# Mixer stage of a streaming encoder layer: query and gate blocks in one series, late adaLN blocks joined in fours, masks added on VectorE, adaLN weights in quarter-wide tiles

### Which function is being tuned?

```python
def _adaln(c, w_ada, b_ada):                       # w_ada: 2048 x 12288
    h = jax.nn.silu(c) @ w_ada + b_ada
    return jnp.split(h[:, None, :], 6, axis=-1)
def _block(x, c, fox_fn, band_fn, w_ada, b_ada, norm_mix, norm_ffn, w_in, b_forget,
           w_branch_fox, w_branch_band, w_out, w_query, sub_keys, expert_u, expert_v):
    sh1, sc1, g1, sh2, sc2, g2 = _adaln(c, w_ada, b_ada)
    xm = _rmsnorm(x, norm_mix) * (1 + sc1) + sh1
    fq, fk, fv, logf, bq, bk, bv, ga, gb = _mixer_inputs(xm, w_in, b_forget)   # xm @ w_in, split
    ya, fox_state = fox_fn(fq, fk, fv, logf)       # 8 heads, mask, decay from the cumulated logf
    yb, band_state = band_fn(bq, bk, bv)           # 8 heads, mask and a bias by relative position
    merged = jax.nn.sigmoid(ga) * (ya @ w_branch_fox) + jax.nn.sigmoid(gb) * (yb @ w_branch_band)
    x = x + g1 * (merged @ w_out)
    xf = _rmsnorm(x, norm_ffn) * (1 + sc2) + sh2
    x = x + g2 * _peer(xf, w_query, sub_keys, expert_u, expert_v)
    return x, fox_state + band_state
```

### What was edited?

Late adaLN blocks are no longer spread over the tokens: after each four blocks, four products with 32 columns each sum the partition groups into four quadrants of one bank, VectorE adds a bias that was loaded into SBUF, and two rows are stored for each block; the tail reads these rows back with a broadcast over the tokens. An adaLN tile now holds four chunks of 128 rows by 256 columns instead of two by 512, and gives four products, one for each partition group. Query and gate blocks become one series of 12 blocks ("wide") in bank 7, whose tiles are put between the two halves of each key/value product, as are the adaLN tiles; the last six of the first key/value parts, the forget gate and the first query tiles are interleaved too. The mask (and the band bias, into which GpSimd adds the mask beforehand) is added by VectorE in the operation that also finds the row's extreme; ScalarE's exponential then reads SBUF instead of PSUM.

```diff
-        self.rows = [c.sb(f"ada_rows{b}", [P, WIDE]) for b in range(2)]
+        self.rows = [c.sb(f"ada_rows{b}", [P, WIDE]) for b in range(NBLK)]
         self.features = c.sb("ada_features", [P, ADA_FIRST * 4, 2])
-        self.staged = c.sb("ada_staged", [OWN, WIDE])
-        self.dram = c.nc.dram_tensor("ada_tokens", [ADA_BLOCKS - ADA_FIRST, OWN, WIDE], F32, kind="Internal").ap()
+        self.late = c.sb("ada_late", [P, WIDE])
+        self.dram = c.nc.dram_tensor("ada_pairs", [LATE_GROUPS, 2, D], F32, kind="Internal").ap()
...
-        for kk in range(KPT):
-            chunk = i * KPT + kk
-            q = chunk % 4
-            mm = pe.matmul(bank[q * QUAD:(q + 1) * QUAD, :], self.cond_act[:, chunk, :], w[:, kk * WIDE:(kk + 1) * WIDE],
-                           start=(chunk < 4), stop=(chunk >= DC - 4), skip_group_check=True)
+        half, step = divmod(i, DC // 4)
+        at = slice(half * NARROW, (half + 1) * NARROW)
+        for q in range(4):
+            mm = pe.matmul(bank[q * QUAD:(q + 1) * QUAD, at], self.cond_act[:, step * 4 + q, :], w[:, q * NARROW:(q + 1) * NARROW],
+                           start=(step == 0), stop=(step == DC // 4 - 1), skip_group_check=True)
         mm.then_inc(self.ws.whole_used, 1)
...
-        if n >= 2:
-            dve.wait_ge(*self.c.full_at[self.turned_slot[n - 2]])
-        dve.tensor_copy(self.rows[n % 2][:], self.c.bank(4 + n % 2)).then_inc(self.rows_ready, 1)
+        before = n - NBLK
+        if before >= ADA_FIRST:
+            dve.wait_ge(*self.c.full_at[self.joined_slot[(before - ADA_FIRST) // NBLK]])
+        elif before >= 0:
+            dve.wait_ge(*self.c.full_at[self.turned_slot[before]])
+        dve.tensor_copy(self.rows[n % NBLK][:], self.c.bank(4 + n % 2)).then_inc(self.rows_ready, 1)
 
     def turn(self, pe, n):
         c = self.c
         a, _ = c.take_slot(pe)
         pe.wait_ge(self.rows_ready, n + 1)
-        if n < ADA_FIRST:
...
-            for f in range(4):
-                mm = pe.matmul(a[:, f * 2:(f + 1) * 2], self.rows[n % 2][:, f * P:(f + 1) * P],
-                               self.k["add_features"][:], start=True, stop=True)
-        else:
-            m = n - ADA_FIRST
-            pe.matmul(a[0:OWN, :], self.k["add_tokens"][:], self.rows[n % 2][:], start=True, stop=False)
-            mm = pe.matmul(a[0:OWN, :], self.k["ident"][0:ADA_BLOCKS - ADA_FIRST, m:m + 1].broadcast_to([ADA_BLOCKS - ADA_FIRST, OWN]), self.k["b_late"][:], start=False, stop=True)
+        for f in range(4):
+            mm = pe.matmul(a[:, f * 2:(f + 1) * 2], self.rows[n % NBLK][:, f * P:(f + 1) * P],
+                           self.k["add_pair"][:, 0:2], start=True, stop=True)
         mm.then_inc(c.out_ready, 1)
         c.count_fill()
 
@@ -266,29 +266,38 @@
         c = self.c
         self.turned_slot[n] = c.emptied
         a, _ = c.full_slot(dve)
-        if n < ADA_FIRST:
-            at = slice(4 * ADA_ORDER[n], 4 * ADA_ORDER[n] + 4)
-            op = dve.tensor_tensor(self.features[:, at, :], a[:, 0:8].rearrange("p (f c) -> p f c", c=2),
-                                   self.k["b_first"][:, at].unsqueeze(2).broadcast_to([P, 4, 2]), ALU.add)
-        else:
-            m = n - ADA_FIRST
-            if m:
-                dve.wait_ge(self.stored, 16 * m)
-            op = dve.tensor_copy(self.staged[:], a[0:OWN, :])
-        op.then_inc(c.out_read, 1)
-
-    def store(self, act, n, read):
-
-        m = n - ADA_FIRST
+        at = slice(4 * ADA_ORDER[n], 4 * ADA_ORDER[n] + 4)
+        dve.tensor_tensor(self.features[:, at, :], a[:, 0:8].rearrange("p (f c) -> p f c", c=2),
+                          self.k["b_first"][:, at].unsqueeze(2).broadcast_to([P, 4, 2]), ALU.add).then_inc(c.out_read, 1)
+
+    def join(self, pe, g):
+
+        c = self.c
+        a, _ = c.take_slot(pe)
+        pe.wait_ge(self.rows_ready, ADA_FIRST + (g + 1) * NBLK)
+        for q in range(NBLK):
+            mm = pe.matmul(a[q * QUAD:(q + 1) * QUAD, :], self.k["add_pair"][:], self.rows[q][:], start=True, stop=True,
+                           skip_group_check=True)
+        mm.then_inc(c.out_ready, 1)
+        c.count_fill()
+
+    def add_bias(self, dve, g):
+        c = self.c
+        self.joined_slot[g] = c.emptied
+        a, _ = c.full_slot(dve)
+        dve.wait_ge(self.bias_in, 16 * (g + 1))
+        dve.tensor_tensor(self.late[:], self.late[:], a, ALU.add).then_inc(c.out_read, 1)
+
+    def load_bias(self, act, g, bias):
+        if g:
+            act.wait_ge(self.stored, 16 * NBLK * g)
+        act.dma_start(self.late[:], bias[g]).then_inc(self.bias_in, 16)
+
+    def store(self, act, g, read):
+
         act.wait_ge(self.c.out_read, read)
-        act.dma_start(self.dram[m], self.staged[:]).then_inc(self.stored, 16)
...
-    parts = [(j, u) for j in range(NBLK - 1) for u in range(PARTS)]
+    parts = [(j, u) for j in range(NBLK) for u in range(PARTS)]
     for tile in range(ADA_FIRST * WIDE_TILES):
         n, i = divmod(tile, WIDE_TILES)
         steps.append(("ada", n, i))
@@ -366,75 +376,124 @@
             steps.append(("ada_turn", n - 1))
             if n % 2 == 0:
                 steps.append(("norm", n // 2 - 1))
-        if tile >= 3 * WIDE_TILES - 1 and tile % 4 == 3 and len(parts) > 2:
+        if tile >= 3 * WIDE_TILES - 1 and tile % 4 == 3 and len(parts) > PARTS + 2:
             steps.append(("part", *parts.pop(0)))
-    steps += [("part", *parts.pop(0)), ("ada_turn", ADA_FIRST - 1), ("norm", NBLK - 1), ("part", *parts.pop(0))]
-    steps += [("part", NBLK - 1, u) for u in range(PARTS)]
...
+    ada = [(n, i) for n in range(ADA_FIRST, ADA_BLOCKS) for i in range(WIDE_TILES)]
+    wide = [(b, i) for b in range(3 * NBLK) for i in range(WIDE_TILES)]
+    joins, turns, stores, biases = [], [], [], []
 
     def some_ada(count):
 
-        steps.extend(stores)
-        stores.clear()
-        for n in turns:
-            steps.append(("ada_turn", n))
-            stores.append(("ada_store", n))
-        turns.clear()
         for n, i in ada[:count]:
             steps.append(("ada", n, i))
+            if i == WIDE_TILES - 1 and n % NBLK == NBLK - 1:
+                joins.append((n - ADA_FIRST) // NBLK)
+        del ada[:count]
+
+    def some_wide(count):
+        for b, i in wide[:count]:
+            steps.append(("wide", b, i))
             if i == WIDE_TILES - 1:
-                turns.append(n)
-        del ada[:count]
-
-    def some_gate(count):
-        for g, i in gate[:count]:
-            steps.append(("gate", g, i))
-            if i == WIDE_TILES - 1:
-                stores.append(("gate_store", g))
-        del gate[:count]
-
-    stores += [("kv_store", 0), ("kv_store", 1)]
-    for step in (("forget",), ("query", 0), ("forget_turn",), ("query", 1), ("forget_sum",), ("scores", 0), ("query", 2),
-                 ("turn_v", 0), ("turn", 0), ("query", 3), ("values", 0), ("pad", 0)):
-        steps.append(step)
-        if step[0] == "query":
-            some_ada(6)
-    for p in range(2, 2 * PAIRS):
-        for m in range(4):
-            steps.append(("kv", p, m))
-
-            if p < PAIRS:
-                some_ada(7)
-            elif (p, m) > (PAIRS + 1, 0):
-                some_ada(5)
-            else:
-                some_ada(0)
-            some_gate(2)
+                if b < NBLK:
+                    turns.append(b)
+                else:
+                    stores.append(("gate_store", b - NBLK))
+        del wide[:count]
+
+    def settle():
+
+        for g in biases:
+            steps.append(("ada_bias", g))
+        biases.clear()
+        for step in stores:
+            steps.append(step)
+            if step[0] == "ada_store" and step[1] + 1 < LATE_GROUPS:
+                biases.append(step[1] + 1)
+        stores.clear()
+        for b in turns:
+            steps.append(("query_turn", b))
+        turns.clear()
+        for g in joins:
+            steps.append(("ada_join", g))
+            stores.append(("ada_store", g))
+        joins.clear()
+
+    def part():
+        steps.append(("part", *parts.pop(0)))
+
+    part()
+    steps.extend([("ada_turn", ADA_FIRST - 1), ("norm", NBLK - 1)])
+    some_wide(2)
+    part()
+    some_wide(2)
+    some_ada(2)
+    some_wide(2)
+    part()
+    some_ada(3)
+    some_wide(2)
+    part()
+    some_ada(2)
+    steps.append(("forget",))
+    settle()
+    some_ada(3)
+    part()
+    steps.append(("forget_turn",))
+    some_ada(2)
+    part()
+    steps.append(("forget_sum",))
+    some_ada(2)
+    steps.extend([("kv_store", 0), ("kv_store", 1), ("turn_v", 0), ("scores", 0)])
+
+    heavy = [(p, m, i) for p in range(2, 2 * PAIRS) for m in range(4) for i in range(NARROW_TILES)]
+    sample = heavy.index((PAIRS + 1, 0, 1))
+    adas, wides = len(ada), len(wide) - 27
+    done = 2 * NBLK * WIDE_TILES - adas
+    first = (done + adas * sample // len(heavy)) // WIDE_TILES * WIDE_TILES - done
+
+    def ada_until(h):
+
+        if h <= sample:
```

(157 more changed lines are left out.)

122 lines of the change are left out of this document (59 added, 63 removed).

### Where does the old version spend its time?

How to read it: one execution, slowest core, us unless ns; L and a number is a source line. 1 busy time by engine, 2 the same in 40 slices (tenths; PEclk the granted TensorE clock), 3 DMA queues, 4 the chain that set the end, 5 groups by cost and what they waited for, 6 DMA issues and landing times. The chain is left out here.

```text
span 1618.0 us, 17075 instructions; the slowest of 8 cores (1577.6 to 1618.0 us)
## 1 busy us (share of the span) xinstructions
PE 1387.8 (86%) x7106; PEld 835.5 (52%) x7106; DVE 595.8 (37%) x1162; ACT 244.9 (15%) x286; POOL 327.8 (20%) x245
## 2 busy tenths in 40 slices
PE   6899987989898998989999889999767767767766
PEld 4377973457566787857878523344413413412421
DVE  3244443512122232222223611153843742752721
ACT  2122232311111222112212310010000000000001
POOL 0233400011121232121211010002323323323321
PEclk8788877877779999899999999999989999989999
DMA  8977537876565744576756899989999999999996
GB/s 281 322 253 260 183 99 248 270 251 232 190 255 197 271 136 146 212 261 237 268 215 246 276 318 311 321 304 307 345 339 341 335 340 336 336 340 339 338 341 231
DMA packets 103803, 438.17 MB, mean 271 GB/s; under 512 B 15998, under 2 KB 16342, under 8 KB 82238
## 3 DMA queue, kind: packets, MB, share of 16 engines
q1 hardware_dynamic: 72030, 260.82, 46.9%
q0 software_dynamic: 23040, 167.78, 30.3%
q10 hardware_dynamic: 8656, 8.48, 1.8%
HBM read 431.14 MB, written 5.90 MB: 270 GB/s over the span
## 5 line engine op out<-in xcount | busy, mean ns | idle before, releaser
L185 POOL TENSOR_TENSOR weight_lo<-weight_raw,weight_hi 128x1024 fp32r<-128x1024 f32 x66 | 159.4, 2424 | 605.8 <-ACT weight_hi L174 605.7
L174 ACT ACTIVATE weight_hi<-weight_raw 128x1024 fp32r<-128x1024 f32 x162 | 171.5, 1059 | 609.9 <-DMA weight_raw<-in_w_kv 174.3
L1227 PE MATMUL psum<-token_hi,pick_tokens 128*128 128x512 f32 x320 | 144.3, 451 | 47.8 <-DVE hidden L1544 47.8
L185 DVE TENSOR_TENSOR weight_lo<-weight_raw,weight_hi 128x1024 fp32r<-128x1024 f32 x96 | 123.7, 1294 | 137.7 <-ACT weight_hi L174 137.0
L326 PE MATMUL psum<-xm_hi,weight_hi 128*128 128x264 f32 x800 | 170.4, 296 | 3.1 <-POOL weight_lo L185 1.2
L326 PE MATMUL psum<-xm_lo,weight_hi 128*128 128x264 f32 x800 | 167.9, 293 | 0.0
L326 PE MATMUL psum<-xm_hi,weight_lo 128*128 128x264 f32 x800 | 167.8, 292 | 0.0
L236 PE MATMUL psum<-weight_raw,const_cond 128*32 128x512 f32 x768 | 137.4, 699 | 30.8 <-DMA weight_raw<-in_w_ada 30.6
L1234 PE MATMUL psum<-expert_rows_low,group_weights 128*32 128x512 f32 x320 | 110.9, 665 | 57.5 <-DMA expert_rows_high<-in_expert_v,expert_index 30.2
L1234 PE MATMUL psum<-expert_rows_high,group_weights 128*32 128x512 f32 x320 | 110.2, 660 | 29.8 <-DMA expert_rows_high<-in_expert_v,expert_index 29.8
L326 PEld LDWEIGHTS psum<-xm_hi,weight_hi 128*128 128x128 f32 x800 | 130.5, 199 | 8.6 <-issue 6.4
(11 more groups left out here) (244 smaller groups left out, 1606.6 us busy)
## 6 DMA issues: line engine op xcount, KB each, us to landing
weight_raw<-in_w_ada SPq DMA_DIRECT2D x192, 512.0 KB, 8.1
weight_raw<-in_w_gate SPq DMA_DIRECT2D x64, 512.0 KB, 6.9
weight_raw<-in_w_kv SPq DMA_DIRECT2D x48, 512.0 KB, 5.9
weight_raw<-in_w_query_in SPq DMA_DIRECT2D x32, 512.0 KB, 6.8
weight_raw<-in_w_branch SPq DMA_DIRECT2D x32, 512.0 KB, 11.4
weight_raw<-in_w_out SPq DMA_DIRECT2D x32, 512.0 KB, 6.2
weight_raw<-in_w_peer_query SPq DMA_DIRECT2D x32, 512.0 KB, 5.6
weight_raw<-in_w_kv_first SPq DMA_DIRECT2D x16, 512.0 KB, 7.9
```

What stands on the lines that cost most here:

```text
L174: act.activation(self.hi[j % SPLIT][:], self.raw[:, n % RAW], ACT.Copy).then_inc(self.rounded, 1)
L185: eng.tensor_tensor(self.lo[j % SPLIT][:], self.raw[:, n % RAW], self.hi[j % SPLIT][:].bitcast(F32), ALU.subtract).then_inc(self.divided[w ...
L1227: pe.matmul(c.bank(b + q), lhs, x_hi[:, at], start=True, stop=False)
```

### How fast was the old version?

| | before |
|---|---|
| median of 3 runs | 1629.36 us (1618.04 to 1640.47) |
| the profiled execution, its own time | 1619.82 us |
| its span, slowest core | 1618.0 us |
| spans of the 8 cores | 1577.6 to 1618.0 us |
| TensorE (PE) busy in the span | 1387.8 us (86%) |
| VectorE (DVE), ScalarE (ACT), GpSimd (POOL) busy | 595.8, 244.9, 327.8 us |
| moved by DMA | 438.17 MB, mean 271 GB/s |
| granted TensorE clock, mean of the slowest core | 0.908 |

### What was expected?

TensorE was taken to bound the mixer stage, whose end starts the tail. Terms 31 + 13 + 16 + 12 + 8 = 80 us, less 20 of discount, gave 1629 - 60 = 1569 us, most likely 1540 to 1606.

### What happened to the run time?

New time over old: 0.9716, so faster.

| | before | changed |
|---|---|---|
| median | 1629.36 us (1609.11 to 1659.05) | 1573.26 us (1569.48 to 1591.91) |
| ratio to before, 95% interval | | 0.9716 [0.967, 0.9763] |
| the profiled execution, span of the slowest core | 1618.0 us | 1571.7 us |
| first product of the tail (branch projection), median of the eight cores | 910.5 us | 852.7 us |
| from there to the end, median of the eight cores | 689.3 us | 711.8 us |

What follows compares the result with a forecast made beforehand.

Steps and rivals of the forecast that it cites:

- the 20 us of discount: Taken off the 80 us sum for more and shorter products with more weight loads, new waits in an ordered list, and the DMA-bound tail.
- That TensorE bounds the stage: Mixer stage: TensorE busy 165.0 of 180 us between 320 and 500 us, so work leaving it there moves the end.
- The join: Late adaLN blocks, mixer stage: 36.4 us of spread and bias products removed, four joins of 5 us added, net 31 us.
- The masks: Mask and band-bias products of the mixer stage leave TensorE for VectorE and GpSimd, which have room: 13 us.
- Waits for adaLN loads: Mixer stage: TensorE's 19.8 us of waits for bursts of adaLN tiles nearly go when spread between product halves: 16 us.
- Quarter-wide tiles: adaLN tiles: four products side by side cut a tile from 0.63 to about 0.53 us, 12 us on 125 tiles.
- The query turn's wait: Mixer stage: the query blocks' turn no longer stops TensorE for 9.9 us, worth 8 us.
- bound by DMA and gets nothing: The tail, behind the mixer stage: bound by DMA, so no gain there; part of the reason for the discount.
- the clock as its rival: Lower clock kept over the mixer stage's remaining 430 us: some 80 us return, about 1645 us; no chance of its own given.

### Why the prediction came out: right in the total, with four of its terms off

The forecast was 1569 us (1540 to 1606), faster; the kernel took 1573.26 us. The main cause of the gain is TensorE work taken out of a mixer stage that TensorE bounds: 36.4 us of products that spread the late adaLN rows and added their bias became 4.5 us, and some 13 us of mask products went to VectorE. The join alone, on the kernel before, gave 0.9881 [0.9831, 0.993] and ended the stage 28 us sooner. With the joins, masks and tiles of the change but the old order of steps, the kernel took 0.9683 [0.9599, 0.9767] of before, and TensorE was busy 593.1 us in place of 643.8 between 200 us and the stage's end. With the new order as well, which is the change, it was busy 615.5 us, but idle 37.3 in place of 63.7, and the kernel was no faster for it. With the spread put back into the changed kernel, one execution took 0.991 of before.

That 1569 and 1573 us lie so near is in part luck: the stage gave 58 us and not 80, the tail took 23 us back, and the 20 us of discount stood for other things. The ratio of 0.9716 is a gain of 46 us, where 60 were forecast.

- **That TensorE bounds the stage: right.** It was busy 165.0 of 180 us before; the stage's end moved by 58 us on the median core and 70 us on the slowest, of 80 forecast.
- **The join, 31 us net: right** in TensorE's time (36.4 to 4.5 us). In the time of the slowest core it was worth 19 us (11 to 27) alone, and by a single execution about 2% in the changed kernel.
- **The masks, 13 us: near.** The products took 4.8, 4.1 and 4.1 us before. Put back into the changed kernel, they moved the stage's end by 8 us and the time to some 0.983 of before (two executions), against 0.9687 to 0.9716 without them.
- **Waits for adaLN loads, 16 us by spreading the tiles: right as a wait, missed as a gain.** They fell from 19.8 to 3.7 us. But the new order that removes them makes the tiles stand alone or in pairs, and that costs (next point). With the old order put back, these waits and others returned (43.5 us for adaLN loads in the whole stage against 22.0, 13.9 for query rows, 11.1 for split weights), and the kernel was no slower: 0.9683 [0.9599, 0.9767]. The step that failed is that the savings of the new order and of the new tiles were added as if independent.
- **Quarter-wide tiles, 12 us by four products side by side within a tile: wrong as put.** A late tile cost 0.63 us before and 0.65 after, not 0.53. The products of two neighbouring tiles already ran side by side in a burst: at full clock six old tiles took 2.78 us and six new ones 2.80, and only an odd tile cost the old ones more (five of them took 2.77). The tiles' worth is that they pay for the new order: with the old ones in it, a tile took 0.91 us, and the kernel was as slow as before (0.9994 [0.9924, 1.0064]). In bursts, in the old order, the new tile does take 0.53 us, so that there the 12 us were about right. The Trainium skill, page "TensorEngine Tiling (Array Packing)", section "Key Properties", says that different tiles of the array can load weights and multiply in parallel; the lone tiles agree: 1.05 us with two groups filled, 0.64 us with four and the same number of columns in all.
- **The query turn's wait, 8 us: missed.** Its 9.9 us for the query rows went, but waits for the copy of the turned queries (6.6 us) and a split weight from GpSimd (6.3 us) appeared in its place, and that for the gates' staged rows grew from 2.0 to 6.7 us; the wait for VectorE's split weights fell by 9.7 us (10.3 to 0.6). Another 7 us were lost at the end: the new order puts the last gate block behind everything else, and TensorE waits 7.1 us, in place of 0.8, while it is stored (read from the traces and the code; no run tests it).
- **The tail is "bound by DMA and gets nothing": wrong, it lost 23 us.** Its first three projections take all of it (214.2 us against 191.8), and at the low clock TensorE binds them: it was busy 119.4 of 120 us from 880 to 1000 us. The prediction named the clock as its rival, as a low clock over the rest of the mixer stage. It came elsewhere: 0.81 over the branch and output projections, on all eight cores of the profile, 698 ns a product in place of 592. Two cores of one execution of a like kernel (the masks put back), one with and one without it, differ by 26 us over the three projections. The price that the prediction gave this rival, some 80 us for 430 us at 0.79, is low too: with TensorE busy 93.5% of them, 430 x 0.935 x (1.00/0.79 - 1) is 107 us.

Where the new order's gain went is thus shown in part: by the profiles the stage ends only 5 us sooner than in the old order (852.7 against 857.6 us), since what is saved in waits (idle 37.3 against 66.2 us from 200 us on) is spent on work (615.5 against 593.1 us busy), of which 15 us are tiles that stand alone (0.65 against 0.53 us on 128 tiles). And the tail takes 711.8 against 690.0 us. Why the projections meet the low clock more often in the new order stays open. In the branch projection it was met by 8 and 6 of 8 cores in the two profiles of the changed kernel, by 2 to 4 in three variants that kept the new order, and by none in the kernel before, the join alone, and both profiles of the old order with the rest as changed; but in one of these two, four cores met it from the next projection on, and their tails took 714.1 to 716.5 us. It is not cured by standing still ahead of them: with four pauses of 10 us for TensorE at the end of the mixer stage, all eight cores had 698 ns on one chip and none on another, where the clock had been high before the first pause already.

### What carries over to other kernels?

Count an engine's removed instructions in the stage that it bounds; that part of a sum holds. Savings that come from spreading small work between large work are not to be added to savings on the small work itself: ask first whether the pieces ran side by side in a burst, and shape a piece so that it fills the engine alone before it is spread. Do not put work whose result must still be stored last in a stage that ends for all engines together. And see which stage behind the faster one runs TensorE without a break, since a clock episode that falls there shows in full in the slowest core, while one under a stage bound by loads did not lengthen it here.

### What did the runs show of the hardware?

The granted clock of 0.81 came in stretches of 150 us and more (on core 0 of the changed kernel from about 160 to 400 us, at 0.76 to 0.81, and from about 850 to 1000) and mostly by pairs of cores: with the masks put back, cores 6 and 7 had 0.80 to 0.81 from 880 to 1000 us, in the projections, while cores 0 to 5 had 0.97 to 0.99. It is neither of TensorE's two levels (1.2 and 2.4 GHz). The Trainium skill, page "TensorE: Matmul & The Clock Gate", section "Seeing it yourself", tells of a peak-current limit of 13/16 (81.2%) that takes a whole die once three of its cores run dense matmuls. The value agrees with the 0.81 of the traces. The extent does not: here two cores of a die had it while the other two, running the same products, had the full clock, and the measurement decides.

Where loads bind, the low clock cost nothing to see: in the kernel before, core 0 was granted 0.79 and 0.77 from 1300 to 1500 us, in the expert stage, and took 689.1 us from the first branch product to its end (917.4 to 1606.5), like the median core's 689.3.

The lower level came behind the pauses. On core 6 of the kernel with four pauses TensorE stood still for 10.25 us and was then granted 0.50 from 674.5 to 678 us, which is 1.2 GHz, and 1.00 from 679 us on; two records of a 264-column product took 0.64 us together and then 0.41. So a pause cost more than its length: 40 us of pauses ended the stage 56 us later than in the changed kernel on the same chip.
